# A two-layer transformer kernel on one core: where the gates of a token block are transposed and copied

**Profiler page.** One profiled execution on the slowest core, in us unless ns is written; L12 is line 12 of the kernel. 1 busy time (PEld: TensorE's weight loads), 2 busy tenths in 40 slices (PEclk: granted clock), 3 DMA queues, 4 the chain that ended last, 5 costly groups with the idle time before them and its releaser, 6 DMA issues.

```text
span 3016.0 us, 34871 instructions
## 1 busy us (share of the span) xinstructions
PE 2616.6 (87%) x12817; PEld 2209.9 (73%) x12817; DVE 2022.6 (67%) x4242; ACT 1096.5 (36%) x2268; POOL 423.9 (14%) x325
## 2 busy tenths in 40 slices
PE   4897669858677899999999999999999799688887
PEld 3554347758677899999999999788887577444445
DVE  5665377897988799989998786444442353555453
ACT  3434323316455433333333333322222333144332
POOL 0110000000122222234444340000000000100000
PEclk8999779979888999999999999999999898699999
DMA  6220162234578999989988674133332232000001
GB/s 227 88 80 1 35 237 77 89 112 168 184 261 268 326 315 317 321 301 312 310 312 277 245 272 146 56 98 97 99 91 84 72 103 84 0 15 15 15 15 42
DMA packets 174681, 464.93 MB, mean 154 GB/s; under 512 B 14512, under 2 KB 77488, under 8 KB 172592
## 3 DMA queue, kind: packets, MB, share of 16 engines
q1 hardware_dynamic: 122096, 284.43, 28.7%
q0 software_dynamic: 36864, 134.23, 12.4%
q10 hardware_dynamic: 15552, 44.05, 3.9%
HBM read 425.95 MB, written 36.70 MB: 153 GB/s over the span
## 4 chain that ended last, share of the span: by engine, by line
PE 68%; DVE 22%; ACT 4%; issue 3%; DMA 2%; ACTq 0%; DVEq 0%; SPq 0%
PE banks L711 57%; PE banks L825 3%; DVE weights_r L1103 2%; DVE small L1241 2%; DVE act_f L1352 2%; PE banks L754 1%; PE banks L1053 1%; DMA ring_mem<-in_ada_w 1%; DVE root_mem L1347 1%; PE banks L916 1%; ACT arena L1711 1%; DVE arena L1427 1%; PE banks L1030 1%; DVE arena L1438 1%; PE banks L814 1%
## 5 line engine op out<-in xcount | busy, mean ns | idle before, releaser
L711 PE MATMUL banks<-act_r,weights_r 128*128 128x512 f32 (+1 forms) x6408 | 1368.6, 373 | 105.7 <-DVE weights_r L1103 66.8
L711 PEld LDWEIGHTS banks<-act_r,weights_r 128*128 128x128 f32 x6408 | 1189.4, 193 | 262.6 <-issue 75.6
L1103 DVE TENSOR_TENSOR weights_r<-ring_mem,weights_r 128x512 fp32r<-128x512 f32 x597 | 393.5, 701 | 370.8 <-ACT weights_r L1672 370.3
L711 PE MATMUL banks<-arena_r 128*128 128x384 f32 x3072 | 549.7, 337 | 15.5 <-DVE arena_r L1103 15.5
L711 PEld LDWEIGHTS banks<-arena_r 128*128 128x128 f32 x3072 | 534.8, 188 | 25.3 <-DVE arena_r L1103 22.2
L1672 ACT ACTIVATE weights_r<-ring_mem 128x512 fp32r<-128x512 f32 x597 | 340.4, 620 | 323.1 <-PE banks L711 298.9
L1672 ACT ACTIVATE arena_r<-arena 128x512 fp32r<-128x512 f32 x272 | 151.0, 619 | 209.8 <-PE banks L711 207.8
L1711 ACT ACTIVATE arena<-banks 128x512 f32<-128x512 f32 (+3 forms) x260 | 135.0, 530 | 224.9 <-PE banks L711 111.3
L1103 DVE TENSOR_TENSOR arena_r<-arena,arena_r 128x512 fp32r<-128x512 f32 x272 | 182.2, 725 | 19.2 <-ACT arena_r L1672 16.3
L1491 DVE SCALAR_TENSOR_TENSOR res<-banks,mod,res 128x384 f32<-128x384 f32 x256 | 144.2, 609 | 67.5 <-PE banks L711 67.3
L1241 DVE TENSOR_REDUCE small<-banks 128x1 f32<-128x128 f32 (+3 forms) x176 | 84.6, 485 | 132.8 <-PE banks L1054 106.7
(11 more groups left out here) (211 smaller groups left out, 2764.5 us busy)
## 6 DMA issues: line engine op xcount, KB each, us to landing
ring_mem<-in_peer_u SPq DMA_DIRECT2D x128, 512.0 KB, 6.5
arena<-in_peer_v SPq DMA_DIRECT2D x128, 512.0 KB, 5.3
ring_mem<-in_a_w_in SPq DMA_DIRECT2D x64, 512.0 KB, 3.5
ring_mem<-in_ada_w SPq DMA_DIRECT2D x48, 512.0 KB, 4.7
gates_scratch<-arena ACTq DMA_DIRECT2D x12, 2048.0 KB, 7.2
arena<-gates_scratch SPq DMA_DIRECT2D x32, 768.0 KB, 11.9
gelus_scratch<-arena ACTq DMA_DIRECT2D x48, 192.0 KB, 1.9
sq_mem<-gelus_scratch ACTq DMA_DIRECT2D x48, 192.0 KB, 6.1
```

Source lines behind the costliest of these rows:

```text
L711: last = e.matmul(out_, a, b, start=start and n == 0, stop=stop and n == len(pairs) - 1)
L1103: last = e.tensor_tensor(lo, src[:, piece], hi.bitcast(F32), ALU.subtract)
```

**Starting point.**

| what | value |
|---|---|
| median of 3 runs | 3022.51 us |
| the profiled execution, its time / its span | 3017.81 us / 3016.0 us |
| busy in the span: PE, DVE, ACT | 87%, 67%, 36% |
| stretch 640-660 us: PE, DVE busy; granted clock | 7.47, 15.77 of 20 us; 0.57 |
| stretch 680-720 us: PE, DVE busy; granted clock | 35.01, 31.47 of 40 us; 0.94 |
| stretch 720-760 us: PE, DVE busy; granted clock | 35.19, 32.02 of 40 us; 1.00 |
| stretch 760-780 us: PE, DVE busy; granted clock | 12.81, 16.61 of 20 us; 0.75 |
| stretch 780-800 us: PE, DVE busy; granted clock | 10.91, 20.00 of 20 us; 0.76 |
| stretch 800-840 us: PE, DVE busy; granted clock | 33.51, 34.75 of 40 us; 0.91 |

**Task.**

```python
def one_chunk(hb):                        # a chunk of 128 tokens
    q = (hb @ w_q).reshape(C, PEER_HEADS, 2, PEER_DK_HALF)
    s = jnp.einsum('thpd,hpnd->thpn', q, sub_keys)
    sv, si = lax.top_k(s, PEER_TOPK)
    cand = sv[:, :, 0, :, None] + sv[:, :, 1, None, :]
    cidx = si[:, :, 0, :, None] * PEER_NKEYS + si[:, :, 1, None, :]
    ...
    fv, fpos = lax.top_k(cand, PEER_TOPK)
    eidx = jnp.take_along_axis(cidx, fpos, axis=-1)
    g = jax.nn.softmax(fv, axis=-1)
    u = u_tab[eidx]
    a = jax.nn.gelu(jnp.einsum('ted,td->te', u, hb), approximate=False)
    coef = (g * a).astype(hb.dtype)
    return jnp.einsum('te,ted->td', coef, v_tab[eidx])
```

**Change tried.** Three new "turn" steps enter the list, one for each of blocks 1 to 3, right before the spreading of the block. The transposes on TensorE and the three copies on ScalarE are issued at "turn" instead of at the second half of "pick". VectorE has no instruction at "turn"; its own program keeps its order. For blocks 1 and 2 four stash steps and the choice of the next block now lie between the pick and the transposes, for block 3 one stash step.

```diff
@@ gate_steps
         yield from stash()
         if tb + 1 < TB:
             yield from sums(tb + 1)
+        if tb:
+            yield ("turn", tb)
         tasks = []
@@ tensor_program
-                elif step[0] == "pick" and step[2] == 1 and step[1]:
+                elif step[0] == "turn":
                     tb = step[1]
                     b = bank(("gij", tb), ("gij_copy", (tb, 2)))
                     w.wait_ge(*at("gij", tb))
@@ scalar_program
-                elif st_[0] == "pick" and st_[1]:
+                elif st_[0] == "turn":
                     tb = st_[1]
                     for j, dst in enumerate((g_t, i_t, j_t)):
                         copy("gij_copy", (tb, j), dst[:, tb * P - FETCHED:(tb + 1) * P - FETCHED], bank_of(("gij", tb))[:, j * P:(j + 1) * P],
```

**Forecast.** Around the picks VectorE was taken to set the pace; its 9.6 us of waits less 0.5 that stays make about 9 us, of which 8.5 reach the end, giving 3014 us, range 3008 to 3020.5 us.

**Effect.** The kernel needs nearly the same time, 0.32% less.

The change took the kernel from 3022.59 to 3013.05 us (medians of 20 runs each): the ratio is 0.9968 with a 95% interval of 0.9961 to 0.9976, that is 7.3 to 11.8 us less. The profiled execution took 3012.92 us. Its page (the span, busy time by engine, and the granted clock in 40 slices) hardly moves, and the 40 clock digits are those of the kernel before.

What follows compares the result with a forecast made beforehand.

Steps and rivals of the forecast that it cites:

- What is on the path: After the picks of blocks 1 to 3: VectorE's waits for late high halves, 9.6 us, not TensorE's 41 us of idleness.
- The hiding place: Blocks 1 and 2, between pick and spreading: transposes and copies hide behind choosing, so TensorE reaches the turn before VectorE reaches the spreading.
- the twenty microseconds of choosing: Blocks 1 and 2: over 20 us of choosing for the transposes and copies to hide behind.
- Block 3: After block 3's pick: VectorE makes one low half of 1.3 us, meets the copies, and perhaps 0.5 of 2.22 us stays.
- What reaches the end: After the picks: of about 9 us won, 8.5 reach the end, as what follows is bound by computation and starts earlier.
- the half microsecond that was taken off: From the picks to the end: the step from about 9 us won to the 8.5 us expected to reach the end.
- The engines' work: Whole change: nothing is added on any engine.
- The way to the other side: Spreadings: lower TensorE clock, about 0.85 in block 1's, gives back some 14 us, kernel about 3028; slower by over 0.2%: 0.07.

**Why the prediction was right.**

The main cause, shown by the runs: in the kernel before, TensorE and ScalarE stood at the transposes of a pick before they had run the next stash linear and written the next high half of its split weights, and VectorE, which paces these stretches, then waited for those high halves, 9.6 us over three picks (2.22, 1.92, 2.22, 1.00 and 2.22 us). The change lets that linear and those high halves go first. All five waits are gone, one of 0.50 us is new, and the three stretches from a pick to the first one-hot compare of its spreading became 9.19 us shorter together; the kernel went from 3022.59 to 3013.05 us.

Point by point:

- What is on the path. The forecast was that the 41 us in which TensorE stands at the transposes are not what is won, and only VectorE's 9.6 us of waiting behind them are. That held. Two runs with the same standing time of TensorE (23.9 us) differed threefold: with transposes and copies behind one stash the stretches became 9.20 us shorter and the kernel took 3011.64 us; with the transposes alone put off they became 2.84 us shorter and the kernel took 3020.13 us, beside 3020.47 us for the kernel before.
- Both engines must be let go. With the copies alone put off, the stretches became only 1.78 us shorter: in block 1 the first wait moved whole into the second, 4.18 us where there had been 2.22 and 1.92, and only block 3 won anything. The two halves give 4.62 us apart and 9.20 together.
- The order is the cause, not the transposes. With the transposes left in their old place and the stash moved ahead of the pick's second half, ScalarE was still held for 34.1 us and TensorE for 28.9 us, and the stretches became 6.67 us shorter all the same. The kernel took 3009.72 us, ratio 0.9968 (0.9952 to 0.9985), which is too coarse to size the gain.
- The hiding place. The forecast was that TensorE would be at the turn before VectorE needs it. It was, by over nine microseconds in block 1 (copies from 666.5 to 667.1 us, compare at 676.6 us). But the twenty microseconds of choosing that the forecast leaned on were not needed: with transposes and copies one stash behind the pick, the three stretches were the same within 0.02 us.
- Block 3. About 0.5 us of its 2.22 us of waiting was to stay, because VectorE then meets the copies. It was 0.50 us.
- What reaches the end. The forecast was 8.5 us of 9, since what follows is bound by computation and starts that much earlier; for the half microsecond that was taken off it gave no mechanism. In the traces 7.53 of the 9.19 us reached the end of the stage; the spreadings took 0.39, 0.13 and 1.14 us more, and for blocks 1 and 2 no cause was sought. The kernel's own medians say 9.5 us with an interval of 7.3 to 11.8, which holds 7.5, 8.5 and 9.2 alike and can't choose between them. That the forecast of 3014 us lies within 1 us of the measured 3013.05 is luck at that closeness, as single executions scatter over 12 us.
- The engines' work. The forecast was that nothing is added on any engine. Each engine ran as many instructions as before, but TensorE's busy time rose by 6.9 us (2616.6 to 2623.5) in the two traces, and no cause was sought.
- The way to the other side was TensorE's clock: if block 1's spreading ran at about 0.85 for its 70 us, and the others lost a little, 14 us were to be given back. That did not come about. The granted clock over the 70 us of block 1's spreading is 0.95 in both traces, and over 90 us of block 2's 0.86 in both; only block 3 shows a lower clock at its start, where 1.14 us was given back. TensorE no longer runs a linear right before block 3's spreading, and the granted clock of the first 9 us of it fell from 0.88 to 0.50. In these two rows, of the kernel before and of the change, the columns are the window, its length, busy us of PE, PEld, DVE, ACT and POOL, granted clock, DMA share and GB/s:

```profile
902.00:911.00 9.00, 6.90 (x41) 6.57 (x40) 8.98 (x19) 2.65 (x7) 2.08 (x2) 0.88 0.49 144
```

```profile
896.00:905.00 9.00, 5.44 (x23) 4.86 (x23) 8.50 (x20) 2.37 (x8) 2.08 (x2) 0.50 0.43 137
```

TensorE's own instructions from there on, in the kernel before:

```profile
905.89 1.05 PE L916 MATMUL banks<-arena 128*128 128x128 f32 x8
...
911.87 5.04 PE L711 MATMUL banks<-act_r,weights_r 128*128 128x384 f32 x24
...
923.62 5.92 PE L711 MATMUL banks<-act_r,weights_r 128*128 128x384 f32 x24
```

and with the change:

```profile
898.60 2.04 PE L918 MATMUL banks<-arena 128*128 128x128 f32 x8 [2.50 <-DVE arena L1440]
901.70 3.88 PE L918 MATMUL banks<-arena 128*128 128x128 f32 x16 [1.06 <-ACT arena L1869]
905.34 4.43 PE L713 MATMUL banks<-act_r,weights_r 128*128 128x384 f32 x24
...
917.91 6.43 PE L713 MATMUL banks<-act_r,weights_r 128*128 128x384 f32 x24
```

The first eight matmuls of the spreading took 2.04 us where they had taken 1.05, which is the 1.2 GHz level against 2.4. That by itself cost VectorE nothing: from its first compare to the low half beside the next linear it took 10.95 us, against 10.93 before. Twenty microseconds on, a linear took 6.43 us where it had taken 5.92, and VectorE had to wait 1.23 us for the spreading's matmuls behind it:

```profile
925.28 1.12 DVE L1429 TENSOR_SCALAR arena<-consts,arena 128x128 f32<-128x128 f32 x4 [1.23 <-PE banks L918]
```

With the transposes left in place and only the stash moved ahead, the clock was also 0.50 at the start of block 3's spreading, and that spreading took 102.43 us, not longer than the 102.96 before. So a low clock at the start doesn't by itself make a spreading longer. But there the clock was 1.00 from about 33 us on, where the kernel before had 0.89 and then 0.93 and the change 0.94 and then 0.87, so that run doesn't say what the low start costs when the rest is alike. Whether the clock is the cause of the 1.14 us, perhaps by where the slow stretches fall among the linears, was not tested and stays open.

The Trainium skill's page "Perfetto Trace Analysis", section "Optimization Strategies", advises to optimize the engines that block the critical path when the matmul engine idles for them. The trace agrees that the blocking engine is the one to look at: TensorE stood 40.9 us for VectorE at the transposes, and the gain came from VectorE's own waits. The idle time of TensorE did not measure it: its standing at the transposes fell by 17.0 us (40.9 to 23.9) with the transposes alone put off, and nothing measurable was won in the kernel's time.

**What to carry to other kernels.**

Where engines walk one list of steps in order, a hand-over that waits for a slow third engine also holds everything behind it in both waiting engines; put independent work that the slow engine will ask for next ahead of the hand-over; here one step was enough. Price it by the waits of the pacing engine just after the hold, not by the idle time of the engines that are held. And let go of every engine in the chain: releasing ScalarE alone moved the wait in two of three blocks, and releasing TensorE alone won 2.84 of 9.20 us.

**What the runs showed that was not expected.**

Two halves of one change, worth 1.78 and 2.84 us of the stretches alone, were worth 9.20 together, because in blocks 1 and 2 a high half needs both a ScalarE that is free and a slot that TensorE has freed. The stretches of VectorE repeat from kernel to kernel within 0.05 us (39.17, 39.18, 39.19), while whole executions of one kernel scatter over 12 us (3014.59 to 3026.74 for the kernel before): at the size of 2 or 3 us the trace shows what the timings can't.
